# Adding old residual rows by accumulating transfers instead of on VectorE, in a two-layer streaming encoder

### Which function is being tuned?

```python
x = x + ga1[:, None, :] * rmsnorm(m, g_norm[i, 1])
h = modulate(rmsnorm(x, g_norm[i, 2]), sh2, sc2)
...
xs[grp] = x + ga2[:, None, :] * rmsnorm(f, g_norm[i, 3])
```

### Which lines change?

Every chunk of the old residual is added by a DMA that accumulates from DRAM onto the gated chunk in SBUF. GpSimd issues it once VectorE has gated the chunk, in the same queue as the weights, so its instruction stream now interleaves both (`edge`, `held`). ScalarE's square, the spill and the final stores wait for the accumulating transfers, which have 48 semaphores of their own. The staging slots and their loads by SyncE go. In `edge_plan` a chunk costs one VectorE instruction fewer and the lag ahead of the second half is 4 us longer; at e2, TensorE does the statistics' matmuls next to a "V" slot ahead of the slot's products.

```diff
@@ edge_plan
-                clock += lag
+                clock += lag + 4.0
             for c in range(NCH):
-                clock += 2 * dve_us(b - a) + more if kind == "r" else dve_us(b - a)
+                clock += dve_us(b - a) + more if kind == "r" else dve_us(b - a)
@@ pe, edge
+                if s and "V" in (slot[0], slots[s - 1][0]):
+                    x_stats(e, steps[s - 1], tiles)
                 block(slot)
-                if s:
+                if s and "V" not in (slot[0], slots[s - 1][0]):
                     x_stats(e, steps[s - 1], tiles)
@@ act, edge_steps
-                    h.wait_ge(*S["res"]((e, t, c)))
+                    h.wait_ge(*self.old_sem(t, c)((e, t, c)))
@@ dve
-        def added(e, t, c, a, b):
-            o = TB[t][0]
-            h.wait_ge(*self.old_sem(e, t, c)((e, t, c)))
-            h.wait_ge(*S["res"]((e, "m", t, c)))
-            h.tensor_tensor(out=self.X[t][:, c, a - o:b - o], in0=self.X[t][:, c, a - o:b - o],
-                            in1=self.ZR[t][:, c % 6, a - o:b - o], op=ALU.add).then_inc(*S["res"].up((e, t, c)))
@@ pool
+        def onto(e, t, c, src, a, b):
+            o = TB[t][0]
+            h.wait_ge(*S["res"]((e, t, c)))
+            h.dma_start(out=self.X[t][:, c, a - o:b - o], in_=src[:, c, a:b], accum_op=ALU.add
+                        ).then_inc(*self.old_sem(t, c).up((e, t, c), 16))
+
+        def edge(e, src, held):
+            base, slots, steps = self.EDGE[e]
+            tl = tiles_from(base)
+            loads_to(self.plan_ix[held(slots[0])[0]] + RING - 1)
+            for s, slot in enumerate(slots):
+                for kind, t, c in steps[s]:
+                    if kind == "r":
+                        if t and c == 0:
+                            h.wait_ge(*S["xq"]((e, t - 1, NCH - 1)))
+                        onto(e, t, c, src, *tl[t])
+                if slot[2] == 2:
+                    for name in held(slot):
+                        loads_to(self.plan_ix[name] + RING)
+        edge("e1", self.xin, held(0, lambda i: [("out", i)]))
+        edge("e2", self.rs, held(0, lambda i: [("down", 0, i, p) for p in range(3)]))
...
+        edge("e3", self.rs, held(1, lambda i: [("o", i)]))
         loads_to(len(self.plan) - 1)
+        for t in TAIL:
+            for c in range(NCH):
+                onto("e4", t, c, self.rs, *tiles_from(BASE1)[t])
@@ sp
-        def old_rows(e, t, cs, src, a, b):
-            o = TB[t][0]
-            for c in cs:
-                if c >= 6:
-                    h.wait_ge(*S["res"]((e, t, c - 6)))
-                h.dma_start(out=self.ZR[t][:, c % 6, a - o:b - o], in_=src[:, c, a:b]).then_inc(*self.old_sem(e, t, c).up((e, t, c), 16))
-
         def spill(e, t, a, b):
             o = TB[t][0]
-            h.wait_ge(*S["res"]((e, t, NCH - 1)))
+            h.wait_ge(*S["xq"]((e, t, NCH - 1)))
@@ store
-        h.wait_ge(*self.sigs["res"](("e4", t, c0 + 3)))
+        for c in range(c0, c0 + 4):
+            h.wait_ge(*self.old_sem(t, c)(("e4", t, c)))
```

More of the change, by code:

```diff
@@ L313, in signals @@
                   "rs0", "rs1", "rs2", "sh0", "sh1",
-                  "xs0", "xs1", "xs2", "xs3", "xs4", "xs5",
-                  "xt0", "xt1", "xt2", "xt3", "xt4", "xt5",
+                  *(f"x{t}_{c}" for t in range(3) for c in range(NCH)),
                   "wt0", "wt1", "wt2", "wt3", "wt4", "wt5", "wt6"):
@@ L456, in unit, with old_sem @@
         return g
-    def old_sem(self, e, t, c):
-        n = TAIL.index(t) if e == "e4" else t
-        return self.sigs[f"{'xt' if n == 1 else 'xs'}{c % 6}"]
+    def old_sem(self, t, c):
+        return self.sigs[f"x{t}_{c}"]
     def up_order(self):
@@ L1155, in gated @@
                                            scalar=self.DER[:, kg, c, s:s + 1], in1=self.ST[:, lo:hi], op0=ALU.mult, op1=ALU.mult)
-            x.then_inc(*S["res"].up((e, "m", t, c)))
-        def added(e, t, c, a, b):
-            o = TB[t][0]
-            h.wait_ge(*self.old_sem(e, t, c)((e, t, c)))
-            h.wait_ge(*S["res"]((e, "m", t, c)))
-            h.tensor_tensor(out=self.X[t][:, c, a - o:b - o], in0=self.X[t][:, c, a - o:b - o],
-                            in1=self.ZR[t][:, c % 6, a - o:b - o], op=ALU.add).then_inc(*S["res"].up((e, t, c)))
+            x.then_inc(*S["res"].up((e, t, c)))
         def edge_steps(e, steps, mph, kg, src, tiles):
-            pend = None
             for kind, t, c in steps:
@@ L1172, in edge_steps @@
                     gated(e, t, c, a, b, kg, src)
-                    if pend:
-                        added(e, *pend)
-                    pend = (t, c, a, b)
-                else:
-                    if pend:
-                        added(e, *pend)
-                        pend = None
+                else:
                     if c == 0:
@@ L1435, in pool, with held @@
         h.memset(self.HAL[:, 2 * NJ, :], 0.0).then_inc(*pl.up("hal"))
+        def onto(e, t, c, src, a, b):
[16 more added lines that the diff above has]
+                        loads_to(self.plan_ix[name] + RING)
+        def held(layer, what):
+            return lambda slot: {"L": what(slot[1]), "U": [("up", layer, slot[1], 0), ("up", layer, slot[1], 1)], "K": [("k", slot[1])],
+                                 "V": [("v", 0), ("v", 1)], "Q": [("q", slot[1])]}[slot[0]]
+        edge("e1", self.xin, held(0, lambda i: [("out", i)]))
+        edge("e2", self.rs, held(0, lambda i: [("down", 0, i, p) for p in range(3)]))
         loads_to(self.plan_ix["q", 6])
@@ L1457, in sp, with edge @@
         out = S["d_out"]
-        def old_rows(e, t, cs, src, a, b):
-            o = TB[t][0]
-            for c in cs:
-                if c >= 6:
-                    h.wait_ge(*S["res"]((e, t, c - 6)))
-                h.dma_start(out=self.ZR[t][:, c % 6, a - o:b - o], in_=src[:, c, a:b]).then_inc(*self.old_sem(e, t, c).up((e, t, c), 16))
         def spill(e, t, a, b):
             o = TB[t][0]
-            h.wait_ge(*S["res"]((e, t, NCH - 1)))
+            h.wait_ge(*S["xq"]((e, t, NCH - 1)))
             h.dma_start(out=self.rs[:, :, a:b], in_=self.X[t][:, :, a - o:b - o]).then_inc(*S[f"rs{t}"].up(e, 16))
[L1471 to L1482, removed]
+        def edge(e, base):
+            for t, (a, b) in enumerate(tiles_from(base)):
+                spill(e, t, a, b)
         h.dma_start(out=self.EB[0:32, :], in_=self.ebase).then_inc(*S["d_cn"].up("eb", 16))
@@ L1510, in sp @@
         h.dma_start(out=self.o_ust, in_=self.USTATE[:, :, :]).then_inc(*S["d_us"].up("ust", 16))
-        edge("e1", 30, self.xin, lambda t: ("out", NCH - 1, t))
+        edge("e1", 30)
         h.wait_ge(*S["ev"](("fst", 0, NJ - 1)))
@@ L1514, in sp @@
         h.dma_start(out=self.CFFN[:, :, :, :], in_=self.cffn[:, 1, :, :, :]).then_inc(*S["d_cf"].up("cf1", 16))
-        edge("e2", 30, self.rs, lambda t: (("down", 0), NCH - 1, t, len(PIECES) - 1))
+        edge("e2", 30)
         h.wait_ge(*S["tn"](("e2", 2, NCH - 1)))
@@ L1539, in sp @@
             h.dma_start(out=self.o_vss[s, 96:128, :], in_=self.VS[1][64 + 32 * s:96 + 32 * s, :]).then_inc(*ks.up(("v", s) if s == 0 else "ks", 16))
-        edge("e3", BASE1, self.rs, lambda t: ("o", NCH - 1, t))
+        edge("e3", BASE1)
         h.wait_ge(*S["ev"](("fst", 1, NJ - 1)))
         h.dma_start(out=self.o_fst[:, 1, :, :], in_=self.FST[:, :, :]).then_inc(*out.up("fst1", 16))
[L1543 to L1556, removed]
+        for t in TAIL:
+            for c0 in (0, 4, 8, 12):
+                self.store(h, t, c0)
         for n in ("d_us", "d_f0", "d_ks"):
```

### What did one profiled run look like?

How to read it: one execution, slowest core, us unless ns; L and a number is a source line. 1 busy time by engine, 2 the same in 40 slices (tenths; PEclk the granted TensorE clock), 3 DMA queues, 4 the chain that set the end, 5 groups by cost and what they waited for, 6 DMA issues and landing times.

```text
span 3947.7 us, 63114 instructions; the slowest of 8 cores (3919.1 to 3947.7 us)
## 1 busy us (share of the span) xinstructions
PE 3420.6 (87%) x23640; PEld 1910.3 (48%) x23640; DVE 1339.5 (34%) x2660; ACT 1179.4 (30%) x3316; POOL 293.4 (7%) x569
## 2 busy tenths in 40 slices
PE   4289987866999999999997697779759999999995
PEld 3145543432555555555554353335426566665563
DVE  0221114154444444410004308771454444440005
ACT  3321116454222222211114426663552222221111
POOL 0100010000101010101110000000000000000000
PEclk8599998987999999999998795558879999999997
DMA  7968882364666666655557540002634454443446
GB/s 190 158 129 163 169 167 38 69 179 106 102 102 103 101 103 101 104 98 102 102 99 191 144 75 1 1 1 49 167 89 82 80 91 77 90 82 63 74 74 191
DMA packets 155594, 405.51 MB, mean 103 GB/s; under 512 B 18496, under 2 KB 57760, under 8 KB 155040
## 3 DMA queue, kind: packets, MB, share of 16 engines
q0 software_dynamic: 79584, 283.41, 41.8%
q1 hardware_dynamic: 75712, 118.06, 10.1%
HBM read 620.52 MB, written 42.21 MB: 168 GB/s over the span
## 4 chain that ended last, share of the span: by engine, by line
PE 76%; ACT 7%; DVE 6%; DMA 6%; issue 4%; SPq 0%; DVEq 0%; ACTq 0%; POOL 0%; POOLq 0%
PE ps L494 71%; ACT H L833 2%; DMA WT<-w_mod 2%; DMA Z<-rs 2%; DVE X L1154 2%; PE ps L619 2%; ACT X L1076 1%; PE ps L753 1%; DVE X L1380 1%; PE ps L752 1%; DVE X L1383 1%; DMA Z<-xin 1%; DVE Z L1148 1%; PE ps L738 1%; DVE X L1162 1%
## 5 line engine op out<-in xcount | busy, mean ns | idle before, releaser
L494 PE MATMUL ps<-H,WT 128*128 128x384 bf16 (+4 forms) x11616 | 2005.6, 335 | 178.6 <-ACT H L833 168.2
L494 PEld LDWEIGHTS ps<-H,WT 128*128 128x128 bf16 x11616 | 1114.5, 99 | 1035.0 <-issue 217.6
L494 PE MATMUL ps<-X,WT 128*128 128x384 bf16 (+3 forms) x2688 | 465.2, 331 | 0.0
L494 PE MATMUL ps<-Z,WT 128*128 128x384 bf16 (+3 forms) x2304 | 427.8, 340 | 23.3 <-ACT Z L998 16.3
L494 PEld LDWEIGHTS ps<-X,WT 128*128 128x128 bf16 x2688 | 256.8, 98 | 193.0
L494 PEld LDWEIGHTS ps<-Z,WT 128*128 128x128 bf16 x2304 | 223.1, 99 | 200.9 <-issue 35.5
L842 ACT ACTIVATE H<-ps 128x384 bf16<-128x384 f32 (+3 forms) x96 | 47.9, 499 | 630.9 <-PE ps L494 630.9
L1432 POOL DMA_DIRECT2D WT<-w_up x176 | 93.1, 529 | 1366.9 <-PE ps L494 1366.9
L1154 DVE SCALAR_TENSOR_TENSOR X<-H,DER,ST 128x32 f32<-128x32 bf16 (+4 forms) x160 | 66.9, 453 | 376.0 <-ACT ST L827 376.0
L888 ACT ACTIVATE X<-X 128x386 f32<-128x386 f32 (+3 forms) x156 | 83.4, 535 | 347.6 <-DVE X L1216 347.5
L833 ACT ACTIVATE H<-Z,MODT,DER 128x32 bf16<-128x32 f32 (+5 forms) x320 | 157.2, 581 | 91.3 <-DVE Z L1148 91.3
(11 more groups left out here) (131 smaller groups left out, 2755.5 us busy)
## 6 DMA issues: line engine op xcount, KB each, us to landing
WT<-w_mod POOLq DMA_DIRECT2D x192, 512.0 KB, 8.9
WT<-w_up POOLq DMA_DIRECT2D x176, 512.0 KB, 5.3
WT<-w_down POOLq DMA_DIRECT2D x64, 512.0 KB, 8.6
X<-X SPq DMA_DIRECT2D x256, 85.6 KB, 7.2
WT<-w_in POOLq DMA_DIRECT2D x32, 512.0 KB, 11.1
rs<-X SPq DMA_DIRECT2D x3, 4096.0 KB, 12.6
WT<-w_down POOLq DMA_DIRECT2D x32, 384.0 KB, 7.0
Z<-rs SPq DMA_DIRECT2D x48, 256.0 KB, 6.3
```

What stands on the lines that cost most here:

```text
L494: x = h.matmul(out, lhsT=l, rhs=r, start=(first and i == 0), stop=(last and i == n - 1))
```

### What were the times without the change?

| what | value |
|---|---|
| time, median of 3 runs | 3975.46 us (3961.82 to 4025.05) |
| profiled execution, its own time | 3949.38 us |
| its span, slowest core | 3947.7 us |
| TensorE busy | 3420.6 us (87%), 23640 matmuls |
| VectorE busy | 1339.5 us (34%) |
| ScalarE busy | 1179.4 us (30%) |
| GpSimd busy | 293.4 us (7%) |
| GpSimd's DMA queue | 283.41 MB, 41.8% of the 16 engines' span |
| SyncE's DMA queue | 118.06 MB, 10.1% of the 16 engines' span |

### What was expected?

It took TensorE as the bound except at three edges and the tail, where a serial tile pipeline idles it; edges at -3 us each and the tail at +5 gave about -4 us, so 3971 us, range 3930 to 4040.

### Did it help?

The kernel now needs 1.5% more time.

| what | before | after |
|---|---|---|
| time, median (lowest to highest), 4 runs each | 4000.26 us (3961.82 to 4263.46) | 4021.97 us (4017.81 to 4084.54) |
| ratio after to before | | 1.0152, 95% interval 1.0132 to 1.0173 |
| profiled execution's span, slowest core | 3947.7 us | 4022.4 us |
| VectorE busy | 1339.5 us | 1245.5 us |
| GpSimd busy | 293.4 us | 466.1 us |

The ratio leaves out executions in which the cores of one die ran at a lower clock; the medians hold them. The change costs 1.5%: 0.0152 x 3962 us (the lowest time before) is 60 us. VectorE did lose 94 us of work, and the kernel became slower.

What follows compares the result with a forecast made beforehand.

Steps and rivals of the forecast that it cites:

- a sum of -4 us: Whole kernel: three edges at -3 us each and the tail at +5 us, about -4 us; within 2% 0.83.
- TensorE idles in the edges because tiles pass a serial pipeline: Sub-layer edges: TensorE busy 106.58 of 180 us and 108.75 of 170, waiting on gate, add, square, statistic, root, scale.
- VectorE saves 9.5 us a tile, half of it on the path, 13 us an edge: Edges: dropping 593 ns additions passes a 16-chunk tile 9.5 us sooner, up to 28 us an edge, perhaps half on the path.
- 3 us an edge as the gain: Each of three edges: counted at -3 us in the forecast's sum.
- Latency of 4 us or more behind the last gate of every tile, 12 us an edge: Edges: transfers start only after the gate, so landing latency, 4 us or more a tile, adds 12 us an edge.
- 1 to 1.4 us a chunk, VectorE's old pace: Edges: GpSimd's issue at 529 ns or slower and reading the target give 1 to 1.4 us, like gate plus addition.
- So the edges come out even, within 10 us each: Three edges: savings on VectorE and new transfer costs about cancel, within 10 us each.
- The tail, 0 to +10 us: Tail: DMA 0.85 busy; accumulating 8.4 MB costs what the additions returned, plus one more landing, 0 to +10 us.
- The risk: half the pace, and weights delayed in the same queue, 4090 us: Accumulation at half the estimated pace, delaying weights: each edge loses 30 us, tail 25, near 4090 us; slower by over 2% 0.13.

Runs made afterwards that it cites:

- the old clock in the changed kernel: The changed kernel with the earlier edge_plan estimate (two VectorE instructions per first-half chunk, no 4 us extra lag), accumulating transfers kept; ratio to the kernel before 1.0169.

### Why was the prediction wrong?

The forecast was 3971 us, hardly moved from before (a sum of -4 us), and the kernel took 4022 us, slower by 1.5% (interval 1.3 to 1.7%), some 60 us. The time lay in the range of 3930 to 4040 us, the direction was wrong.

**The main cause.** An accumulating transfer takes the 16 DMA engines about twice as long as a plain one of the same bytes, and in the tail and in parts of the edges these engines then became the limit. With the accumulation replaced by an overwrite of the same bytes, issued by GpSimd at the same points, the ratio to the kernel before fell from 1.0152 to 0.9969; with half the bytes in as many accumulating transfers it fell to 0.9978. The factor of two is that of the packets: one of 2048 B took 178 ns (median) when it accumulated and 84 ns in SyncE's plain loads of the same rows before; GpSimd's own overwriting packets of 4632 B took 179 ns. In what full engines delivered, the factor was 1.5: 179 GB/s where only accumulating transfers ran, 277 GB/s where only overwriting ones did. The Trainium skill, in "Collectives: The Full Stack", section "The bandwidth ceiling: the fold count and why AG ≠ RS ≠ AR", gives a factor of two for another case, a ring of four ranks: ReduceScatter runs at half the rate of AllGather, since its add needs two source reads, which go through one ring. The packets here agree with the factor; no run here shows the two reads.

**Step by step.**

- *TensorE idles in the edges because tiles pass a serial pipeline.* Right as to where the change acts. In the profiled executions the edges grew by 16, 22 and 15 us and the tail by 20, and what lies between the edges changed by 1.1 us or less (the 5.5 us more ahead of the first edge also went away in the kernel with half the bytes, whose code is the same up to there).
- *VectorE saves 9.5 us a tile, half of it on the path, 13 us an edge.* The work did go: VectorE was busy for 61.03 us instead of 86.88 in the second edge. It gave nothing measurable. With overwriting transfers, which offload VectorE as much, the ratio was 0.9969, no better than 0.9947 for VectorE's own additions under the same plan of steps. The sum then took 3 us an edge as the gain, which its own terms, 13 us less 12, do not give.
- *Latency of 4 us or more behind the last gate of every tile, 12 us an edge.* Right in kind: the first square of a tile came 5 to 8 us after the root, most often 3 us before. Alone it was harmless, as the overwriting kernel pays most of it (4 to 7 us).
- *1 to 1.4 us a chunk, VectorE's old pace.* Right as a pace: in tile 1 the squares came 1.3 us apart (median over the edges and cores), 1.26 with VectorE adding under the same plan; in tile 2 1.0 against 1.26. The issue by GpSimd was put at 529 ns, the time of a weight load's; an accumulating one took 853 ns or more.
- *So the edges come out even, within 10 us each.* This is the step that failed: they lost 16, 22 and 15 us. A chunk at VectorE's old pace now takes the DMA engines whole for that time, and the sum had no term for what else they carry: the weights, in the same GpSimd queue. In tile 1 of the second edge the first square started 7.3 us after the root, and 15 more at 1.3 us would have started by 27 us; the last one started at 36.1 us. Most of the missing 9 us is one gap of 9 to 10 us on every core, in which the engines worked on three weight loads that GpSimd had issued between two accumulations. In the first and third edge single weight loads cut tile 1 in the same way into groups of chunks. With VectorE adding under the same plan, the old rows came through SyncE's queue, the three weight loads of the second edge were issued 4 to 9 us ahead of the root, and the last square of tile 1 started at 25.0, 32.0 and 27.4 us in the three edges, instead of 39.0, 36.1 and 38.9 (in the second the first square itself came late there, at 11.7 us, by a wait for old rows). The overwriting kernel has the same gaps (8 to 11 us in the second edge) and still ran at 0.9969, so alone they are not the loss; they add to a pace of 1.3 us where the overwriting chunks of tile 1 came 0.9 us apart. No run moved the weight loads, so their share of the loss is not shown.
- *The tail, 0 to +10 us.* Too low: 59.1 to 79.0 us. The estimate took the accumulating bytes (8.9 MB, not 8.4) at no more than the price of the additions, in the one stage where the DMA engines were already 0.85 busy. With the tail alone put back to VectorE it took 61.7 us, and the whole kernel 1.0102.
- *The risk: half the pace, and weights delayed in the same queue, 4090 us.* It named the right causes, but put the pace below VectorE's, and spoke of accumulations that delay weights, while the trace shows weights that delay accumulations. The edges lost about 18 us instead of 30, the tail 20 instead of 25.

One thing the forecast left out: the plan of steps that came with the change may help. The kernel before with only the new plan ran at 0.9947 (0.9924 to 0.9971). The whole can then be told as -21 us of plan and +81 us of transfers; with the old clock in the changed kernel, which ran at 1.0169, the transfers cost about 67 us and the clock's gain is inside the noise. Either way the transfers account for the whole loss.

### What carries over to other kernels?

A DMA that accumulates is not a free adder: count it at twice its bytes, and add up all that the DMA engines carry in that stretch (spills, weights, stores) before moving work from a compute engine to them. The mean share of a stage does not clear it: the tail stood at 0.85 before, but the first two edges lost 16 and 22 us from means of 0.55 and 0.63, since what counts is the stretch in which one tile's transfers are on the path. Look also at what else goes through the queue that issues them. And when a change carries a retuned schedule, time the schedule by itself, as its gain can hide the price of the rest.

### What did the runs show of the hardware?

- Accumulation costs the engines in proportion to bytes with a small fixed part: packets of 2048, 1536 and 776 B took 178, 140 and 86 ns (medians, one core), 1024 B with the halved transfers 102 ns. SyncE's plain packets of 2048, 1536 and 776 B took 84, 65 and 38 ns.
- GpSimd took at least 853 ns to issue an accumulating chunk and 539 ns (median) for the same chunk as an overwrite, and its durations rose to 7.1 us where many were outstanding. As the halved transfers show the same durations at a ratio of 0.9978, a long GpSimd row of this kind is a queue seen from outside and no cost by itself.
- Transfers issued by GpSimd and by SyncE share the engines: in the tail of the changed kernel GpSimd's packets took 67.2% and SyncE's 35.1% of the 16 engines' time, together all of it. The 256 KB accumulations landed in 10.8 us there and the last ones (97 KB), issued behind all others, in 36.8 us. The Trainium skill, "DMA: Bandwidth & Descriptors", section "SWDGE vs HWDGE vs iDMA", under "Issuing engines are not separate DMA queues", says that transfers of all issuing engines end up on the same 16 DMA engines and interleave there; by these two shares the trace agrees.
- Within GpSimd's queue, transfers issued later landed later: the accumulation issued right behind three weight loads landed after them, and ScalarE waited 7.76 us for it, with the engines full at 199 GB/s.
